# A bias table that passes through DRAM: fewer copies, another place, and a load in eight parts

## The diff under test

One store now writes sixteen copies of each head's line, after the last gated tile of the second up projection. The table returns in eight loads of sixteen partitions; load n waits until tile 4 + n of the next input projection is summed. The line lies in the constant area, over the one-hot table that its matmuls have read, and no longer beside the buffer of the top-k choice, so that VectorE no longer waits for the stores. The addition of the mask moves behind 22 of the 26 early parts of the choice.

```diff
-        self.scratch = k.nc.dram_tensor("bias_scratch", [12, P * 641], F32)
+        self.scratch = k.nc.dram_tensor("bias_scratch", [12, self.COPIES * 641], F32)
...
-        self.line = k.at(EXTRA0 + 64, 640)
+        self.line = k.const(CA_AT, "hot")
...
-        self.late_vector(dve)
         for part in range(self.EARLY):
+            if part == self.EARLY - 4:
+                self.late_vector(dve)
             self.choose_vector(dve, part, 32)
...
-    def bias_out(self, pool, part):
+    COPIES = 16
+
+    def bias_out(self, pool):
 
         pool.wait_ge(self.setup_act, 1)
-        pool.dma_start(bass.AP(self.scratch.ap().tensor, 3 * part * P * 641, [[P * 641, 3], [641, P], [1, 640]]),
-                      self.line[3 * part:3 * part + 3, :].unsqueeze(1).broadcast_to([3, P, 640])).then_inc(self.scratch_stored, 16)
-
-    def bias_in(self, pool):
-        pool.wait_ge(self.scratch_stored, 64)
-        pool.dma_start(self.bias, bass.AP(self.scratch.ap().tensor, 127, [[640, P], [P * 641, 12], [1, T]])
-                      ).then_inc(self.bias_loaded, 16)
+        pool.dma_start(bass.AP(self.scratch.ap().tensor, 0, [[self.COPIES * 641, 12], [641, self.COPIES], [1, 640]]),
+                       self.line[0:12, :].unsqueeze(1).broadcast_to([12, self.COPIES, 640])).then_inc(self.scratch_stored, 16)
+
+    def bias_in(self, pool, part):
+
+        n = self.COPIES
+        pool.dma_start(self.bias[part * n:part * n + n], bass.AP(self.scratch.ap().tensor, P - 1 - part * n,
+                                                                 [[640, n], [n * 641, 12], [1, T]])).then_inc(self.bias_loaded, 16)
...
-        dve.wait_ge(self.bias_loaded, 16)
+        dve.wait_ge(self.bias_loaded, P // self.COPIES * 16)
...
-            for part in range(4):
-                pool.wait_ge(up.used, 2 + FT + PLAIN * (part + 1))
-                sec.bias_out(pool, part)
+            pool.wait_ge(up.used, 2 + 2 * FT)
+            sec.bias_out(pool)
+            pool.wait_ge(sec.scratch_stored, 16)
             pool.wait_ge(bridge.act.sem, bridge.act.at(0, "3.keep"))
-            sec.bias_in(pool)
+            for part in range(P // sec.COPIES):
+                pool.wait_ge(lin.summed, BASE["e_in"] + 5 + part)
+                sec.bias_in(pool, part)
...
-            dve.wait_ge(sec.scratch_stored, 64)
             sec.vector(dve)
```

## The computation

```python
    bias = bias_tab[t5_bucket(kpos[None, :] - qpos[:, None])]   # (128, 512, heads)
    s = s + jnp.transpose(bias, (2, 0, 1))[None, :, None]       # 4 diff heads
...
    bias = bias_tab[t5_bucket(sel - qpos[None, :, None])]       # 8 sparse heads
    s = s + jnp.transpose(bias, (0, 3, 1, 2))
```

## Baseline

| what | before |
|---|---|
| time, median of 3 (us) | 2375.32 (2373.02 to 2380.53) |
| profiled execution (us) | 2380.81 |
| its span (us) | 2379.0 |
| granted TensorE clock, mean | 0.981 |
| TensorE busy | 2281.1 us, 96% |
| VectorE busy | 1149.0 us, 48% |
| ScalarE busy | 652.1 us, 27% |
| queue of GpSimd (q0): packets, MB | 4944, 7.10 |

### One profiled run, no edit

How to read it: one execution, slowest core, us unless ns; L and a number is a source line. 1 busy time by engine, 2 the same in 40 slices (tenths; PEclk the granted TensorE clock), 3 DMA queues, 4 the chain that set the end, 5 groups by cost and what they waited for, 6 DMA issues and landing times.

```text
span 2379.0 us, 38698 instructions
## 1 busy us (share of the span) xinstructions
PE 2281.1 (96%) x15454; PEld 1526.7 (64%) x15454; DVE 1149.0 (48%) x2701; ACT 652.1 (27%) x1461; POOL 5.6 (0%) x9
## 2 busy tenths in 40 slices
PE   7999999998999999999999897999999998999998
PEld 3555555555788888865486776888845554444553
DVE  7455555552766662254336565632553564222542
ACT  2222222211333320145332222301221452113541
POOL 0000000000000000000000000000000000000000
PEclk9999999999999999999999999999899998999998
DMA  2100000002222222211113232222212110221111
GB/s 105 61 32 32 32 32 32 20 20 90 89 89 80 81 99 98 85 33 39 54 54 95 91 103 74 106 98 85 106 53 80 36 45 36 72 72 51 36 36 71
DMA packets 27123, 154.78 MB, mean 65 GB/s; under 512 B 5856, under 2 KB 5984, under 8 KB 13152
## 3 DMA queue, kind: packets, MB, share of 16 engines
q1 hardware_dynamic: 22032, 145.57, 17.1%
q0 software_dynamic: 4944, 7.10, 1.3%
HBM read 146.61 MB, written 6.03 MB: 64 GB/s over the span
## 4 chain that ended last, share of the span: by engine, by line
PE 88%; DMA 5%; DVE 5%; issue 1%; ACT 1%; DVEq 0%; SPq 0%; ACTq 0%
PE banks L1868 14%; PE banks L1329 11%; PE banks L1201 7%; PE banks L1129 6%; DMA arena<-up 5%; PE banks L2358 5%; PE banks L1248 3%; PE banks L2210 3%; PE banks L508 3%; PE banks L476 3%; PE banks L498 2%; PE banks L1171 2%; PE banks L1838 2%; PE banks L2244 2%; PE banks L2222 2%; PE banks L2955 2%
## 5 line engine op out<-in xcount | busy, mean ns | idle before, releaser
L1868 PE MATMUL banks<-arena 128*128 128x256 f32 x2016 | 443.0, 381 | 30.9 <-DMA arena<-up 25.9
L1868 PEld LDWEIGHTS banks<-arena 128*128 128x128 f32 x2016 | 383.5, 191 | 90.9 <-issue 36.4
L1329 PE MATMUL banks<-arena 128*128 128x256 f32 x1232 | 267.5, 378 | 0.0
L1329 PEld LDWEIGHTS banks<-arena 128*128 128x128 f32 x1232 | 232.3, 189 | 33.5
L1201 PE MATMUL banks<-arena 128*128 128x512 f32 x384 | 170.8, 602 | 0.0
L1923 ACT ACTIVATE arena<-banks 128x256 f32<-128x256 f32 x180 | 69.0, 384 | 282.8 <-PE banks L1868 282.8
L2083 DVE SCALAR_TENSOR_TENSOR arena<-arena 128x511 f32<-128x511 f32 (+1 forms) x144 | 108.2, 752 | 68.2 <-ACT arena L1932 51.0
L1129 PE MATMUL banks<-arena 128*128 128x512 f32 x320 | 141.1, 602 | 0.0
L2311 DVE CUSTOM_DVE_ANT_0 arena<-banks,arena 128x256 f32<-128x256 f32 (+3 forms) x160 | 70.8, 472 | 132.7 <-PE banks L2210 132.2
L2279 ACT ACTIVATE arena<-arena 128x128 f32<-128x128 f32 (+3 forms) x192 | 101.5, 530 | 121.9 <-DVE arena L2311 121.8
L2067 DVE TENSOR_TENSOR arena<-arena 128x512 f32<-128x512 f32 x144 | 97.3, 691 | 74.3 <-DMA arena<-up 57.9
(11 more groups left out here) (324 smaller groups left out, 3186.3 us busy)
## 6 DMA issues: line engine op xcount, KB each, us to landing
arena<-up SPq DMA_DIRECT2D x44, 1024.0 KB, 4.8
arena<-down SPq DMA_DIRECT2D x16, 1408.0 KB, 6.1
arena<-w_mix SPq DMA_DIRECT2D x8, 1728.0 KB, 7.0
arena<-e_in SPq DMA_DIRECT2D x12, 1024.0 KB, 4.8
arena<-o_in SPq DMA_DIRECT2D x8, 1024.0 KB, 4.8
arena<-w_o SPq DMA_DIRECT2D x4, 1024.0 KB, 4.9
arena<-q SPq DMA_DIRECT2D x8, 512.0 KB, 3.4
arena<-o_attn SPq DMA_DIRECT2D x4, 1024.0 KB, 4.8
```

The lines of the kernel that those rows point to most:

```text
L1329: ins = pe.matmul(ps[:, bank, LO], w[:, t, :], x[:, t, :], start=first and t == 0, stop=t == last, skip_group_check=not first)
L1868: ins = pe.matmul(out, w[:, q, :], x[:, q, :], start=start and q == 0, stop=q == 3, skip_group_check=not start)
```

## Measured

| | before | after |
|---|---|---|
| time, median (us) | 2374.17 (2369.88 to 2380.53, 4 runs) | 2344.31 (2340.38 to 2344.68, 4 runs) |
| profiled span (us) | 2379.0 | 2342.9 |
| granted TensorE clock, mean | 0.981 | 0.983 |
| TensorE busy (us) | 2281.1 | 2275.8 |
| q0: packets, MB | 4944, 7.10 | 1040, 3.64 |

A forecast was written before the change was run, and what follows sets the result against it. The prediction took TensorE, busy for 96% of the span, to bound the kernel. Its terms summed as 2375.3 - 37.2 + 2, about 2340 us, 8 times in 10 between 2333 and 2350 us.

The forecast's parts named there:

- The loop should run like the first: minus 37.2 us.: Second up projection: without the four bias-line stores it matches the first, saving 30.9 us idle and 6.3 us slower matmuls.
- The store beside the down projection costs 0 to 3 us.: Second down projection: one 480 KB store, issued after the last gate where TensorE has no idle time, adds 0 to 3 us.
- The eight loads cost some 2 us each to land, and 0 to 4 us in all.: Input projection: eight 384 KB loads among the e_in slabs replace one 3072 KB load of 14.1 us, adding 0 to 4 us.
- The way to slower: Input projection: each of eight loads holds up slabs 9.3 us, 74 us for 37 saved, about 2412 us; slower had chance 0.02.
- The sum: Whole kernel: 2375.3 us before, minus 37.2 us for the up loop, plus 2 us, gives about 2340 us.

## Afterwards

### Why the prediction held, and where it was off

The prediction was 2340 us (2333 to 2350 us, faster with 0.95); the kernel took 2344.31 us, 29.9 us less than the 2374.17 us of before by the medians.

The main cause is shown. In the kernel before, four stores of the bias line, 960 KB each, ran beside the second up projection. Each read from three partitions and lasted 31 to 44 us, and weight slabs landed after up to 23.0 us instead of 4.8 us. TensorE stood idle for 30.9 us there, and its granted clock fell to 0.96, so the loop took 255.5 us where the first up loop, without stores, took 218.3 us. After the change both take 218.3 us, and from there to the end the two kernels take the same time.

- **"The loop should run like the first: minus 37.2 us."** Right. The profile after shows 218.3 us, all busy, at a granted clock of 1.00. The twin loop without stores was the right control, and three profiles of the kernel before gave 255.4 to 255.5 us, so the loss is steady. The 4.9 us that the prediction gives for an undisturbed slab are the median of the loop with the stores in it; the first up loop has 4.8 us.
- **"The store beside the down projection costs 0 to 3 us."** It cost nothing: 480 KB landed in 8.2 us, and the stage stayed at 133.4 us, all busy. The spare time has a limit: with all 128 copies, four stores of 960 KB issued together at the new place, the stage took 148.0 us from its first matmul to its last (133.8 us after the change, measured so) and the kernel 2357.14 us.
- **"The eight loads cost some 2 us each to land, and 0 to 4 us in all."** The size of a load was wrong: 384 KB took 5.6 us to land, not the eighth of 14.1 us, so eight loads have 45 us of landing time where one had 14.1 us. On the path they cost nothing: the 120 us of the input projection beside them were busy to the end in both kernels, and the e_in slabs landed in 5.2 us.
- **The way to slower, 2412 us, by 9.3 us for each load**, did not come. The 9.3 us are a mean over unequal stores: TensorE's longest waits on slabs were 10.5 and 11.7 us beside the first and the fourth, and 1.7 and 1.6 us beside the other two. A store of before lasted 31 to 44 us, a load 5.6 us, which the slabs' slack covers. Four stores of 120 KB at the old places, from three partitions too, landed in 5.7 us each and cost nothing either (2343.65 us). So it is not the mere presence of a transfer that costs; the short ones cost nothing.
- **The sum.** It took 37.2 us from one profiled execution and set it against the median. By medians 29.9 us came, by the ratio 33.0 us (27 to 39 us by its interval, 2374.17 us times one less the ratio), so 37.2 us lies inside. The 4.3 us between 2340 and 2344.31 us are smaller than what one stretch varies by before the loop is reached: the window attention took 176.5 us at a granted clock of 1.00 in one profile of the kernel before, and 182.8 and 184.1 us at 0.96 and 0.95 in two others. The changed kernel's profile has the 184.1 us. Nothing that the change touches runs there, and two kernels that differ from the changed one only in how the bias line is stored took 179.4 us (at 0.98) and 176.5 us (at 1.00) in that stretch.

What the prediction left unsaid is why a store of under 1 MB could hold up slabs for so long. With the same bytes at the same places, but read from twelve partitions instead of three (32 copies of all twelve lines in each store), a store landed in 15.0 us instead of 37.2 us, the loop took 225.5 us and the kernel 2347.27 us against 2376.55 us. By the queue's share the store kept 9.6 engines busy instead of 2.4. The Trainium skill (DMA: Bandwidth & Descriptors, Why a DMA increments its semaphore by 16 and not by 1) says that a transfer is split over the largest number of engines up to 16 that divides the slowest dimension of both its sides; by that rule an estimate is 3 engines here, and 12 after the edit. The trace agrees: 2.4 and 9.6 busy engines are both 80% of the estimate. So the price needed many bytes and few engines together, and undoing either was enough or nearly so: fewer copies alone gave the whole gain, the spread alone all but some 7 us of it in the loop. The new place with the four long stores, issued together, gave all but 14 us. That the engines do it, and not the smaller number of small packets that came with the spread, rests on the trace of before: of the 878 packets under 512 bytes around the first store 861 were through before the slab behind a 10.5 us wait was issued, and beside the fourth store, with its 11.7 us wait, it was the same. How long a store lasts and on how few engines it runs were not varied apart from its bytes and its partitions.

### What to carry to other kernels

When one stage runs twice in a kernel, compare the two in busy time and granted clock: work that lies beside only one of them shows its price at once (here 37 us, 31 us of idle and 6 us of slower clock). The bytes of a background store do not tell its price: here the same bytes cost 37 us in four stores of 31 to 44 us each, on 2.4 engines, and some 7 us in stores of 15 us on 9.6 engines. So let it read from twelve partitions and not from three, or write fewer copies, before looking for another place for it. A profiled span holds the luck of one execution in every stage, so take a difference from its stage, and ask how the other stages vary before setting it against a median.

### What the runs showed of the hardware

- A store from 3 partitions of 960 KB took 31 to 44 us, with 2.4 of 16 DMA engines busy; from 12 partitions it took 15 to 16 us with 9.6 busy.
- The stores from three partitions came with many packets under 512 bytes: 3680 in the stretch of four stores, against 608 with twelve partitions and as many bytes, and 288 in the first up loop, which has no store. The cause was not looked into.
- A load of 16 partitions and 384 KB lands in 5.6 us, while 128 partitions and 3072 KB landed in 14.1 us.
- The granted clock fell to 0.90 to 0.92 in the stretches of the up loop with the longest idle times, and the matmuls in the loop took 6.3 us more for it.
